# Sample attention: order of the transposes of cached keys and of the two output transposes on TensorE

### What does this kernel compute?

```python
def nsa_sample(q, kv, gates, cmp_pages, slc_pages, win_buf, page_table, pe_k, wk, pe_v, wv, tbl):
    ...
    kc = compress(cmp_full[:, :, 0], pe_k, wk)
    vc = compress(cmp_full[:, :, 1], pe_v, wv)
    ...
    o = gate_sum(gates, *nsa_attend(q, q_pos, kc, vc, ks, vs, win[:, :, 0], win[:, :, 1], kw_pos, tbl))

def nsa_attend(...):          # for each branch
    s = jnp.einsum('bqgrd,bkgd->bgrqk', q, kw).astype(jnp.float32) * scale + tbl[:, :, t5_bucket(dist)]
    p = masked_softmax(s, mask)
    o_win = jnp.einsum('bgrqk,bkgd->bqgrd', p.astype(vw.dtype), vw)

def gate_sum(gates, o_cmp, o_slc, o_win):
    return gates[:, :, 0] * o_cmp + gates[:, :, 1] * o_slc + gates[:, :, 2] * o_win
```

### Which lines change?

Two of the four "kp" turns of job 1 are put ahead of the "vc" turns, on PE and on ACT. The "o" turn of the first group comes after job 4 instead of job 3. The "o" turn of the second group comes behind the first `p_score` instead of ahead of it. The order in `turn_units` follows. No instruction is added or taken away.

```diff
--- before.py
+++ after.py
@@ -237,13 +237,14 @@
 def turn_units():
 
     keys = [("pe", 0), ("pe", 1)] + [("cp", b, kv) for b in range(NB) for kv in range(2)]
+    keys += [("kp", 1, b) for b in range(2)]
     keys += [("vc", x) for x in range(3)]
     for j in range(-2, NSJ):
         if j + 2 < NSJ and SJOBS[j + 2][1] > 0:
-            keys += [("kp", j + 2, b) for b in range(4)]
+            keys += [("kp", j + 2, b) for b in range(2 if j + 2 == 1 else 0, 4)]
         if j >= 0:
             keys += [("P", j, k) for k in range(len(s_groups(j)))]
-            if j == 3:
+            if j == 4:
                 keys.append(("o", 0))
     keys.append(("o", 1))
     for _, _, _, tiles in steps():
@@ -952,6 +953,13 @@
                 mm = pe.matmul(bank[6 + G][:, 0:24], cpk[0:TS, C_SEL + P * G:C_SEL + P * G + P], kvtok[0:TS, NT, KVC:KVG],
                                start=True, stop=True)
             mm.then_inc(s["gate_mm"], 1)
+            def turn_keys(j, b):
+
+                turn(("kp", j, b), [(P * x, P, page_slot(2 * SJOBS[j][0] + SJOBS[j][1] - 1, b)[:, x, 0:P]) for x in range(NPG)])
+
+            pe.wait_ge(s["page_in0"], 256)
+            for b in range(2):
+                turn_keys(1, b)
             pe.wait_ge(s["cmp_ev"], 2)
             turn(("vc", 0), [(0, P, vcT[:, NB * 32:NB * 32 + NCMP])])
             for G in range(2):
@@ -972,8 +980,8 @@
                     pj = 2 * i + br - 1
                     pe.wait_ge(s[f"page_in{pj}"], 256 if br == 1 else 64)
                     for b in range(5):
-                        if b < 4:
-                            turn(("kp", j, b), [(P * x, P, page_slot(pj, b)[:, x, 0:P]) for x in range(NPG)])
+                        if (2 if j == 1 else 0) <= b < 4:
+                            turn_keys(j, b)
                         if b >= 1:
                             kb = KUNIT[("kp", j, b - 1)]
                             wait_drained(pe, ("kp", j, b - 1))
@@ -1023,10 +1031,9 @@
                     if pend:
                         values(*pend.pop())
                     pend.append((j, k))
-                if j == 3:
+                if j == 4:
                     turn_out(0)
             values(*pend.pop())
-            turn_out(1)
 
 
             def p_score(n, r):
@@ -1081,9 +1088,11 @@
 
             pe.wait_ge(s["btab_in"], 16)
             pe.wait_ge(s["tri_in"], 16)
-            for _, _, jobs, tiles in steps():
+            for q, r, jobs, tiles in steps():
                 for job in jobs:
                     p_score(*job)
+                if q == r == 0:
+                    turn_out(1)
                 for n, x in tiles:
                     if n in DENSE:
                         if x == 0:
@@ -1405,17 +1414,18 @@
                     gp, other = slice(HD * g, HD * g + HD), slice(HD * (1 - g), HD * (1 - g) + HD)
                     sc_.copy(cmph[gp, kv, :], bank[2 * kv + g][other, 1 - g:1 - g + KC_N]).then_inc(s["cmp_half"], 1)
             sc_.wait_ge(s["late_zero"], 4)
+            def drain_key(j, b_):
+                kb = KUNIT[("kp", j, b_)]
+                if kb >= 2:
+                    sc_.wait_ge(s["keys_used"], kb - 1)
+                drain(("kp", j, b_), [(kpT[kb % 2], lambda b: b)])
+
+            for b_ in range(2):
+                drain_key(1, b_)
             drain(("vc", 0), [(vcBD[HD * g:HD * g + NCMP, HD * g:HD * g + HD], lambda b, g=g: b[0:NCMP, HD * g:HD * g + HD])
                               for g in range(KVH)])
             for G in range(2):
                 drain(("vc", 1 + G), [(vctok[:, 1 + G, :], lambda b: b[:, 0:P])])
-
-            def drain_keys(j):
-                for b_ in range(4):
-                    kb = KUNIT[("kp", j, b_)]
-                    if kb >= 2:
-                        sc_.wait_ge(s["keys_used"], kb - 1)
-                    drain(("kp", j, b_), [(kpT[kb % 2], lambda b: b)])
 
             def drain_prob(j, k):
                 pu = PUNIT[("P", j, k)]
@@ -1444,7 +1454,8 @@
 
             for j in range(-2, NSJ):
                 if j + 2 < NSJ and SJOBS[j + 2][1] > 0:
-                    drain_keys(j + 2)
+                    for b_ in range(2 if j + 2 == 1 else 0, 4):
+                        drain_key(j + 2, b_)
                 if j < 0:
                     if j == -1:
                         expo(0)
```

### Where does the old version spend its time?

The page is one execution under the profiler, slowest core; times in us unless marked ns, Lnnn a source line. Parts: engine busy times, 40 slices in busy tenths (PEclk is TensorE's granted clock), DMA queues, the critical chain, the costliest instruction groups (busy, mean ns, idle before and its releaser), DMA issues.

```text
span 1496.8 us, 23049 instructions
## 1 busy us (share of the span) xinstructions
PE 1432.6 (96%) x9191; PEld 1360.7 (91%) x9191; DVE 765.4 (51%) x1283; ACT 488.4 (33%) x984; POOL 461.2 (31%) x455
## 2 busy tenths in 40 slices
PE   6999999888999999999999999999999999999996
PEld 6999988657887787899999999999999999999996
DVE  5499933225878777522424343524253343435257
ACT  5122124236777678422312111111121122112123
POOL 2114202466988889344120101010100101010105
PEclk9999999999999999999999999999999999999999
DMA  8831114943111110233110211202020202111112
GB/s 204 194 79 32 46 32 127 293 116 88 44 29 29 29 30 15 58 86 86 57 32 25 64 43 42 67 23 74 11 75 18 71 21 64 34 56 54 32 49 117
DMA packets 165819, 99.05 MB, mean 66 GB/s; under 512 B 35650, under 2 KB 160537, under 8 KB 165633
## 3 DMA queue, kind: packets, MB, share of 16 engines
q1 hardware_dynamic: 163217, 88.71, 21.4%
q0 software_dynamic: 2496, 8.88, 2.2%
HBM read 78.33 MB, written 13.19 MB: 61 GB/s over the span
## 4 chain that ended last, share of the span: by engine, by line
PE 79%; DVE 8%; SPq 3%; ACT 3%; DMA 3%; issue 2%; POOL 0%; POOLq 0%; DVEq 0%; ACTq 0%
PE psA L1108 16%; PE psB L1108 16%; PE psC L1108 16%; PE psC L763 5%; DVE ybuf L1728 4%; PE psA L1138 2%; DMA zraw<-in_w_in 2%; PE psA L814 2%; PE psC L1138 2%; PE psB L1138 2%; PE psB L814 2%; PE psC L814 2%; PE psD L1078 1%; PE psD L1079 1%; PE psB L1055 1%
## 5 line engine op out<-in xcount | busy, mean ns | idle before, releaser
L2279 POOL TENSOR_TENSOR hid<-hid,rstdB 128x352 f32<-128x352 f32 x66 | 74.8, 1162 | 629.8 <-ACT hid L1565 629.8
L1498 ACT CAST wH<-wraw 128x1024 fp32r<-128x1024 f32 (+1 forms) x132 | 86.8, 658 | 257.7 <-PE psC L1108 178.6
L1949 DVE TENSOR_TENSOR wL<-wraw,wH 128x1024 fp32r<-128x1024 f32 (+1 forms) x132 | 107.5, 814 | 37.7 <-ACT wH L1498 37.7
L2252 POOL TENSOR_SCALAR wide<-wide,small 128x128 f32<-128x128 f32 (+7 forms) x64 | 109.4, 1727 | 23.3 <-DVE small L1923 23.0
L1108 PE MATMUL psA<-gH,wH 128*128 128x352 f32 x352 | 113.8, 323 | 0.7 <-DVE wL L1949 0.7
L1108 PE MATMUL psB<-gH,wH 128*128 128x352 f32 x352 | 113.7, 323 | 0.0
L1108 PE MATMUL psC<-gH,wH 128*128 128x352 f32 x352 | 113.5, 323 | 0.0
L1108 PE MATMUL psA<-gH,wL 128*128 128x352 f32 x352 | 113.2, 322 | 0.0
L1108 PE MATMUL psA<-gL,wH 128*128 128x352 f32 x352 | 113.1, 321 | 0.0
L1108 PE MATMUL psB<-gH,wL 128*128 128x352 f32 x352 | 113.0, 321 | 0.0
L1108 PE MATMUL psB<-gL,wH 128*128 128x352 f32 x352 | 112.9, 321 | 0.0
(11 more groups left out here) (432 smaller groups left out, 4210.0 us busy)
## 6 DMA issues: line engine op xcount, KB each, us to landing
wraw<-in_w_gu SPq DMA_DIRECT2D x44, 512.0 KB
wraw<-in_w_down SPq DMA_DIRECT2D x80, 128.0 KB
zraw<-in_w_in SPq DMA_DIRECT2D x12, 512.0 KB
xa<-in_x_prompt SPq DMA_DIRECT2D x8, 512.0 KB, 8.5
pages<-in_cache_cmp_kv SPq DMA_DIRECT2D x32, 128.0 KB, 2.4
qS<-qH SPq DMA_DIRECT2D x32, 128.0 KB, 2.4
qS<-qL SPq DMA_DIRECT2D x32, 128.0 KB, 2.4
xs<-in_x_prompt SPq DMA_DIRECT2D x8, 512.0 KB, 3.7
```

Of the source, the lines that this page charges most:

```text
L1498: sc_.copy(wH[:, par, 0:nk, :], wraw[:, par, 0:nk, :]).then_inc(s["wH_done"], 1)
L1949: dve.tensor_tensor(wL[:, par, 0:nk, :], wraw[:, par, 0:nk, :], wH[:, par, 0:nk, :].bitcast(F32), ALU.subtract).then_inc(s["wL_done"], 1)
L2252: pool.tensor_scalar(p, p, precs[q % 4][:, r:r + 1], None, ALU.mult).then_inc(s["scaled"], 1)
L2279: pool.tensor_tensor(hid[:, n, :], hid[:, n, :], rstdB[:, c0:c0 + cw], ALU.mult).then_inc(s["up_scaled"], 1)
```

### How fast was the old version?

| what | value |
|---|---|
| median of three runs | 1497.55 us (1496.99 to 1499.79) |
| the profiled execution: its time, its span | 1498.67 us, 1496.8 us |
| PE busy / DVE busy / ACT busy, share of the span | 96% / 51% / 33% |
| mean granted PE clock over the span (1 is full speed) | 0.991 |
| six sample jobs, first score to last "o" turn | 292.38 to 344.0 us of the span |
| ACT copy of a 128x512 "kp" turn | 0.58 to 0.59 us |
| score matmuls of one sequence in jobs 2, 4 and 5 (first row) | 1.04 or 1.05 us |
| 32 value matmuls of branch 1 or 2, jobs 1, 2 and 5 | 2.46 us |
| ACT exponential of job 4: start, end of its sum | 330.22, 331.03 us |
| DVE `finish` of the first group: last operation | 332.59 to 332.94 us |
| first load of prompt queries: last one issued | 335.9 us |
| first maximum of prompt scores on DVE | 344.43 us, after 0.78 us idle |

### What was expected?

PE's one serial order was taken to set the pace in the sample attention. Gains of 1.6 + 1.9 + 0.3 + 1.8 = 5.6 us, less 0.3 us for new waits, gave 1492.2 us, 8 in 10 between 1490.0 and 1494.7.

### Faster or slower?

The edit hardly moved the run time (-0.3%).

| what | before | after |
|---|---|---|
| median, 9 executions each (lowest to highest) | 1497.96 us (1496.72 to 1502.38) | 1494.7 us (1490.42 to 1497.4) |
| ratio after / before, 95% interval | | 0.997 [0.9958, 0.9981] |
| profiled execution: time, span | 1498.67 us, 1496.8 us | 1496.16 us, 1494.3 us |
| mean granted PE clock of the profiled execution | 0.991 | 0.991 |

The account below looks back on a forecast made before the run.

Parts of the forecast that it names:

- the first output's transpose: Sample attention, PE's 2.67 us wait for DVE's sum: job 4's probability turns start at about 331.1 instead of 333.0, 1.9 us.
- The clock behind that wait: 32 value matmuls after the 2.67 us wait take 3.77 us instead of 2.46; full clock would give 1.3 us.
- The key turns: Job 1's first two, 1.57 us, fit PE's 1.88 us wait for DVE: 1.6 us, plus 0.9 us if clock stays full.
- The first prompt score: Fills part of PE's 1.32 us wait before the last output's turn, and DVE gets it earlier: 0.3 us.
- The wait for the prompt's queries: Possible new wait at the start of the prompt attention; with small waits for ACT's copies, 0.3 us taken off.
- 1.8 us for the clock: Part counted of 2.2 us, 0.9 and 1.3, expected if shorter idle times before two sample-attention stretches keep full clock.

Follow-up runs that it names:

- the two comparisons: Changed kernel against the kernel before: first 1494.7 against 1497.96 us; then, run once more with no edit, 1495.3 against 1500.19 us, ratio 0.9966.
- all eight traces: Two each of the kernel before and the changed kernel; one each with only key turns, first output's turn or prompt score moved, or the wait filled (1499.14 us).

### Why was the prediction right, and which step missed?

The forecast was 1492.2 us, 5.4 us under the 1497.55 us known then, in a range of 1490.0 to 1494.7 us, and most likely a gain. The kernel took 1494.7 us, 3.3 us under the 1497.96 us of the kernel before in the same comparison: the right direction and a time on the range's upper edge. Chance has a part in that: the kernel before alone had medians of 1497.96 and 1500.19 us in the two comparisons, and in the second the gain was 4.9 us.

**The main cause of the gain** is the first output's transpose, moved one job later. PE runs one fixed order, and it stood 2.67 us idle for a sum that DVE had not finished, until 333.00 us; the next job's exponential was there at 331.03 us. With that transpose alone moved the idle time was 0.77 us, the stretch from the last sample scores to the last block of values took 6.88 us instead of 8.79 at equal clock, and the kernel took 1497.07 us against 1500.19 us (ratio 0.998, 0.997 to 0.999). The forecast said 1.9 us from the order; it measured 1.91. The rest of that run's gain of 3.1 us lies inside its interval of 1.5 to 4.5 us.

**The clock behind that wait** was put at 1.3 us. Where half clock came, that was near its size: the same stretch, with the output's transpose in its old place, took 10.08, 10.15 and 10.37 us with half clock and 8.79 us without, 1.3 to 1.6 us. But half clock followed this idle time in three of four traces that had it, and in none of four in which it was gone or filled with transposes. Four traces allow no rate, so what is shown is that this term is a chance and not a fixed price; that the idle time brings the half clock is likely by these traces, not shown. Three in four would make the term about 1.0 us, an estimate.

**The key turns**, the transposes of two pieces of cached keys that were moved ahead of the compressed values, were put at 1.6 us for the turns and 0.9 us for the clock, 2.5 us together, less a little. This is the step that failed: they brought 0.9 us. The stretch from the first compressed score to the last score matmul of job 1 took 7.80 us in two traces without the move and 6.94 us in two with it, each with one slow stretch. Where the half clock lasted twice as long it took 8.45, 8.88 and 9.04 us without and 8.00 us with it. Two things were wrong in this step. The clock did not stay up: the idle time ahead of the compressed values' turns shrank from 1.88 to 0.86 us, and the granted clock was still 0.50 at 294 to 297 us, as it was near there in all eight traces taken. What would keep it up there was not tested. And where the clock is low anyway, it matters what runs in it. Before, part of the slow stretch was spent on the two key turns, which end in a wait for ACT's copy in any case: they took 1.57 us from their start to the first multiplication, against 1.39 us for the same in job 2 at full clock. In the changed kernel, the slow stretch falls on key multiplications and the third key turn, which PE runs back to back: 1.12 us for four transposes instead of 0.66, 1.44 us for a pair of multiplications instead of 1.04. So 1.39 us is what the turns are worth at full clock, and about 0.5 us of that was paid back in the shifted slow stretch. With the key turns alone moved, the kernel's time was not told from the kernel before (ratio 0.9994, 0.9985 to 1.0004).

**The first prompt score** was put at 0.3 us and brought 0.24 us: PE starts it 0.35 us behind the start of the last value matmuls, and DVE takes its maximum straight behind the output's sum. The wait for the prompt's queries that was feared did not come.

**What was gained and given back elsewhere.** Set side by side, the two first traces show the changed kernel 5.25 us better off between 288 and 357 us, close to the 5.6 us of the forecast's sum. But 0.9 us of it is a half clock stretch near 351 us which the first trace of the kernel before had and a second trace of it had not. And 3.1 us were given back in prompt work that the change does not touch: 1.4 us near 430 us, behind a wait of 2.24 us which is as long in the kernel before, and 1.7 us near 610 us. Between 250 and 1000 us both first traces have four slow stretches of one length, so in this pair the clock gave nothing on balance: 1.3 and 0.9 us near 334 and 351 us against the 3.1 us. When the changed kernel was run once more with nothing edited, the clock near 430 us was 1.00 and the slow stretch near 610 us half as long, and others had come near 253 and 296 us, again four in all. So the stretch near 430 us and the longer one near 610 us are not tied to the changed order. The forecast took the slow stretches of one trace for a property of the kernel; that let it count 1.8 us for the clock where an average would keep about 1 us, if three times in four is near the true rate.

The Trainium skill, "TensorE: Matmul & The Clock Gate", Part 1, says that the window of activity that sets the clock runs freely, and that the same kernel therefore shows a different number of slow matmuls at its start from run to run. These traces show such a difference in the middle of a kernel: two executions of the changed kernel had their slow stretches at 294, 430 and 608 us and at 253, 294 and 608 us.

By terms at equal clock the change is worth 0.9 + 1.9 + 0.24 = 3.0 us, and, as an estimate from three in four, about 1 us more on average for the stretch near 334 us. That is 4 us, inside both measured intervals: 2.8 to 6.3 us in the first comparison, 2.9 to 7.5 us (ratio 0.9966, 0.995 to 0.9981) in the second, on which 30 executions of the kernel before spread from 1496.75 to 1503.44 us. How the clock's average share divides between the places stays open: it would take many traces of each kernel.

### What carries over to other kernels?

Where one engine runs a fixed order, look for a wait whose follower is already ready, and move the late item behind it: here that brought 1.91 of the 1.97 us between the two ready times, at full clock in both orders. A slow stretch of the clock seen in one trace is not a fixed cost; take the same trace twice, count the clock's part at a fraction, and compare orders on stretches of equal clock. Work moved out of a slow stretch lets other work move in, so its own slow duration is not what is saved.

### What did the hardware show that was not expected?

- Idle time of 2.67 us was followed by clock 0.50 in three traces and by 1.00 in a fourth; 2.24 or 2.25 us near 430 us, the same in all eight traces, by 0.50 in two of them and by 1.00 in six. Two traces of one kernel differed in this, for the kernel before and for the changed one. Stretches at clock 0.50 came one or two at a time.
- What one such stretch costs depends on the work in it: 1.3 to 1.6 us near 334 us, 1.4 us near 430 us and 1.7 us near 610 us in prompt work where PE is busy, 0.9 us near 351 us.
- Sixteen transposes of 128x128 (1.97 us) in the wait of 2.67 us were followed by full clock, in the one trace of that kernel; the kernel's time, 1499.14 us, was not told from the 1500.19 us of the kernel before.
- The same program on one core spread over 6.7 us in 30 executions (1496.75 to 1503.44 us). The mean clock explains only a part of such a spread: of the changed kernel, executions at 0.993 had spans of 1488.8, 1489.9 and 1495.1 us.
